# Branch-gate products split into halves around the key norm of a hybrid encoder trunk

### What is the reference?

```python
    if v_first is None:
        v_first = v
    else:
        v = v + (v_first - v) * jax.nn.sigmoid(v_res_logit.astype(f32))
    ...
    kk = heads(k * k_k)
    kk = kk / jnp.sqrt(jnp.sum(kk * kk, axis=-1, keepdims=True) + 1e-12)
    k = k * (1.0 + (a - 1.0) * k_a)
    ...
    bonus = (jnp.sum(rh * kh * r_k, axis=-1, keepdims=True) * vh).reshape(B, S, RWKV_W)
    return ((y + bonus) * g).astype(p.dtype), v_first
...
    gates = jax.nn.sigmoid((gate_p + b_gate[l]).astype(jnp.float32)).astype(x.dtype)
    merged = (gates[:, :, 0] * (o_fox @ p_fox[l])
              + gates[:, :, 1] * (o_dsa @ p_dsa[l])
              + gates[:, :, 2] * (o_rwkv @ p_rwkv[l]))
```

### What was edited?

Gate unit 2 is split: one half stands ahead of the key norm's sum, the other behind it. Gate unit 3 moves from behind the values' transposes to ahead of them. Gate unit 4 is split: one half ahead of the bonus products, one behind. On ScalarE the sigmoid of unit 2 moves ahead of the copies of the transposed values. No product is added or removed.

```diff
@@ TensorE
                         close_bank(ins, f"{l}zv{g}")
+                gate_half(2, 0)
                 need(pe, "masks", 1)
                 need(pe, "ksq", l + 1)
                 b = open_bank(pe, L + "ks")
                 for j in range(4):
                     ins = mm(b[32 * j:32 * j + 32, 0:T], hsel[:, :], kk[:, j, :], start=True, stop=True)
                 close_bank(ins, L + "ks")
-                gate_unit(2)
+                gate_half(2, 1)
                 need(pe, "kinv", l + 1)
                 kb = [open_bank(pe, f"{l}kb{j}") for j in range(4)]
...
                     close_bank(ins, f"{l}kb{j}")
+                gate_unit(3)
                 need(pe, "v_ready", l + 1)
                 for tt in range(NT):
...
                     close_bank(ins, f"{l}vt{tt}")
-                gate_unit(3)
+                gate_half(4, 0)
                 need(pe, "rk_ready", l + 1)
                 for g in range(2):
...
-                gate_unit(4)
+                gate_half(4, 1)
@@ ScalarE
                   scale=DECAY).then_inc(S["exps_ready"], 1)
+                gate_out(2)
                 evac(f"{l}vt0", vt[:, 0, :])
                 evac(f"{l}vt1", vt[:, 1, :])
-                gate_out(2)
                 gate_out(3)
```

### Where does the old version spend its time?

One profiled execution on the slowest core, in us unless ns is written; L12 is line 12 of the kernel. 1 busy time (PEld: TensorE's weight loads), 2 busy tenths in 40 slices (PEclk: granted clock), 3 DMA queues, 4 the chain that ended last, 5 costly groups with the idle time before them and its releaser, 6 DMA issues.

```text
span 1845.2 us, 42797 instructions
## 1 busy us (share of the span) xinstructions
PE 1789.7 (97%) x19752; PEld 1144.8 (62%) x19752; DVE 385.8 (21%) x804; ACT 237.9 (13%) x479; POOL 49.8 (3%) x106
## 2 busy tenths in 40 slices
PE   6999999999999999999799999999999999999998
PEld 5887778788887887778535344353443534435344
DVE  1356242100001456242310101101011010110101
ACT  1424120100001424120100000000000000000001
POOL 3000200000000000200000000000000000000000
PEclk9999999999999999999799999999999999999999
DMA  6442221644424432226699999999999999999991
GB/s 194 160 137 92 94 93 46 220 144 139 174 96 127 141 137 92 94 78 233 245 337 383 379 379 409 365 391 376 376 412 365 392 376 374 412 368 382 379 379 61
DMA packets 123144, 462.67 MB, mean 251 GB/s; under 512 B 9740, under 2 KB 20670, under 8 KB 106590
## 3 DMA queue, kind: packets, MB, share of 16 engines
q1 hardware_dynamic: 122974, 459.99, 65.8%
HBM read 458.92 MB, written 1.05 MB: 249 GB/s over the span
## 4 chain that ended last, share of the span: by engine, by line
PE 96%; DVE 1%; ACT 1%; issue 1%; DMA 1%; SPq 0%; DVEq 0%; ACTq 0%
PE bank L1068 31%; PE bank L394 25%; PE bank L1085 16%; PE bank L967 4%; PE bank L911 3%; PE bank L748 2%; PE bank L867 1%; PE bank L1022 1%; PE bank L1032 1%; PE bank L956 1%; PE bank L701 1%; PE bank L433 1%; PE bank L388 1%; PE bank L380 0%; DMA slot<-in_ffn_w_gate 0%
## 5 line engine op out<-in xcount | busy, mean ns | idle before, releaser
L1068 PE MATMUL bank<-slot,xg 128*32 128x512 f32 (+1 forms) x6144 | 582.0, 539 | 1.6 <-issue 1.5
L394 PE MATMUL bank<-h,slot 128*128 128x256 f32 x2080 | 462.5, 381 | 0.0
L1068 PEld LDWEIGHTS bank<-slot,xg 128*32 128x32 f32 x6144 | 198.7, 110 | 375.2 <-issue 368.8
L394 PEld LDWEIGHTS bank<-h,slot 128*128 128x128 f32 x2080 | 393.2, 191 | 58.5 <-issue 5.7
L1085 PE MATMUL bank<-slot,aT 128*32 128x256 f32 x5376 | 293.0, 379 | 0.0
L1085 PEld LDWEIGHTS bank<-slot,aT 128*32 128x32 f32 x5376 | 174.7, 110 | 118.8 <-issue 6.2
L2237 DVE TENSOR_TENSOR av<-gs,bank 128x512 f32<-128x512 f32 (+1 forms) x48 | 29.8, 621 | 577.0 <-PE bank L1068 575.0
L967 PE MATMUL bank<-hid,slot 128*128 128x256 f32 x352 | 77.0, 379 | 0.9 <-DVE hid L2096 0.9
L967 PEld LDWEIGHTS bank<-hid,slot 128*128 128x128 f32 x352 | 66.8, 190 | 10.3 <-issue 1.2
L1685 ACT ACTIVATE gs<-bank 128x512 f32<-128x512 f32 (+1 forms) x48 | 25.3, 544 | 284.6 <-PE bank L1068 284.5
L1690 ACT ACTIVATE SpT<-bank 128x512 f32<-128x512 f32 x8 | 4.8, 597 | 413.8 <-PE bank L1115 413.8
(11 more groups left out here) (417 smaller groups left out, 1106.1 us busy)
## 6 DMA issues: line engine op xcount, KB each, us to landing
slot<-in_moe_w_gate SPq DMA_DIRECT2D x32, 2048.0 KB, 12.2
slot<-in_moe_w_up SPq DMA_DIRECT2D x32, 2048.0 KB, 16.9
slot<-in_moe_w_down SPq DMA_DIRECT2D x32, 2048.0 KB, 10.3
slot<-in_moe_w_gate SPq DMA_DIRECT2D x32, 1536.0 KB, 8.7
slot<-in_moe_w_up SPq DMA_DIRECT2D x32, 1536.0 KB, 11.0
slot<-in_moe_w_down SPq DMA_DIRECT2D x32, 1536.0 KB, 8.5
slot<-in_w_in SPq DMA_DIRECT2D x20, 2048.0 KB, 8.0
slot<-in_ffn_w_gate SPq DMA_DIRECT2D x5, 2048.0 KB, 7.9
```

The source lines that it names most:

```text
L394: ins = mm(o, w[:, k, c:c + n], rhs[:, k, :], start=k == 0, stop=k == nk - 1)
L1068: ins = mm(o.rearrange("s (b c) -> s b c", c=32), xg[:, g, k, :], strip(w[:, kk, :], p), start=k == 0, stop=k == KD - 1)
```

### How long did it take before?

| what | before |
|---|---|
| median of 3 runs | 1846.56 us (1845.11 to 1847.92) |
| profiled execution: its time, its span | 1847.03 us, 1845.2 us |
| mean granted TensorE clock | 0.989 of full speed |
| TensorE matmul busy | 1789.7 us, 97% |
| TensorE weight load busy | 1144.8 us, 62% |
| VectorE busy | 385.8 us, 21% |
| ScalarE busy | 237.9 us, 13% |
| chain that ended last, TensorE's share | 96% |

### Faster or slower?

About level: a run takes 0.28% less time than it did.

| what | before | changed |
|---|---|---|
| median of 13 runs, us | 1845.11 (1839.77 to 1850.93) | 1839.79 (1835.54 to 1844.20) |
| ratio to before | | 0.9972, 95% interval 0.9960 to 0.9985 |
| profiled execution: its time, its span, us | 1847.03, 1845.2 | 1839.07, 1837.3 |
| mean granted TensorE clock | 0.989 | 0.991 |
| TensorE matmul busy, us | 1789.7 | 1786.4 |

The change makes the kernel 5.2 us faster (2.8 to 7.4 us by the interval). The two profiled executions are 7.9 us apart, more than the change is worth, so the difference has to be taken apart by stage.

What follows compares the result with a forecast made beforehand. TensorE was taken to set the end, holding 96% of the chain of waits. Gains of 2.1 + 1.9 + 1.6 less 0.8 gave 4.8 us off 1846.6: 1841.8 us, range 1839.0 to 1845.0.

Steps and rivals of the forecast that it cites:

- two stretches: Waits filled: layer 0's norm product for the squares, 2.1 us; layer 1's values' transposes for their operand, 1.9 us.
- The clock behind the wait in layer 1: Unit three in layer 1, 8.71 us against 7.07 in layer 0: full clock expected without the idle time, 1.6 us.
- 0.8 us for four more switches: Cost of two more switches between shapes in each layer, estimated at 0.2 us each: 0.8 us.
- The half unit behind the norm's product: Layer 0: kinv's load comes near 159.4 us, still after the reciprocal's end at 158.6; no new wait.
- ScalarE's order: ScalarE sits 4 to 6 us idle between gates, so its new order delays nobody.
- The prediction's way to end slower: Longer issue gaps in block products or clock falls elsewhere, each about 1.6 us or more: about 1848.5 us; slower 0.04.
- The split of unit 4: Bonus product: rk_ready (722.3 us) comes before unit four's halves let it start; no gain counted for this split.

### Why was the prediction right, and where its terms were off?

The forecast was 1841.8 us (1839.0 to 1845.0), 4.8 us under before; measured were 1839.79 us and a ratio of 0.9972, 5.2 us under before.

A stage below is the time in a trace from the second half of gate unit 1 to the first product behind gate unit 4. There is one trace, of one execution, for each of eight kernels: before, changed, and six that have a part of the change.

**The main cause: the gate units fill two stretches in which TensorE, which holds 96% of the chain that ended last, stood idle for an operand.** In layer 0 it waited 2.09 us for the squares of the keys (ScalarE's squares end at 153.35 us, the norm's product starts at 153.45); with half of unit 2 in that place the stage shrank by 2.11 us, and with that split alone by 2.16 us. In layer 1 it waited 1.91 us for VectorE's mixed values; with unit 3 in that place the wait was gone, and with unit 3 alone put back it was there again, 1.94 us. With both filled the two stages are 5.8 us shorter, 1.6 us of it clock. In the timed runs, the kernel with all of the change but unit 3's move was 1.7 us faster than before instead of 5.2 (ratio 0.9991, 0.9977 to 1.0004; the intervals overlap a little). Neither step alone is resolved by time: with unit 2 split the kernel ran 0.5 us faster (3.1 faster to 1.8 slower), with unit 3 moved 1.1 us (4.8 faster to 2.4 slower). Where the gain lies is therefore read from the stages.

**The clock behind the wait in layer 1.** The prediction took 1.6 us for the stretch at 0.52 of full clock, which is nearly all of it at the lower of the two levels, 1.2 instead of 2.4 GHz. In the profiled pair that held: transposes and third unit together take 7.89 us where they took 9.52, from start to start. What it called a consequence is only a frequent one. Of four traces with a wait of 1.90 to 1.95 us in that place, three show the fall (about 1.7 us lost each), and one shows full clock, though TensorE ran the same products in the same order up to there as in one of the three. The wait of 2.09 us in layer 0 had no fall behind it in any of the three traces that have it. A wait of 2.96 us at the norm that opens layer 1 had one in four traces of eight. The 1.6 us are therefore what an execution gains that would have had the fall; the mean gain of this term is likely smaller, by an amount that the timed runs do not fix. The Trainium skill, "TensorE: Matmul & The Clock Gate", section "What's actually happening", says that the window in which the chip judges TensorE's activity is free-running and does not start with the kernel. A wait of 1.9 us that is followed by full clock in one trace and by half clock in three fits that; no run here shows the window itself.

**The term that was mis-sized: 0.8 us for four more switches.** The prediction read it from a half unit of 3.72 us against half of 7.07 us. The cost measured is about 0.1 us in all: with unit 4 split and nothing to fill, the stages were 34.53 and 38.16 us against 34.53 and 38.20 us; with unit 2 split, layer 0 gave back the whole wait, and in layer 1 kinv's product came 0.05 us sooner in the stage where a wait of 0.17 us had been filled. A group's duration in the timeline runs to the modelled end of its last matmul and overlaps the next group, so starts have to be compared with starts, not durations added. Without that term the sum is 5.6 us, and the two stages show 5.8. That the forecast came within 0.4 us of the timed gain is in part luck: a cost that is hardly there stood against a clock term that only some executions give back.

**The half unit behind the norm's product.** The prediction put kinv's product at about 159.4 us, after the reciprocal's end at 158.6, and so saw no new wait. In the changed kernel, whose stage starts 0.49 us sooner, it came at 158.47, the reciprocal having ended at 158.12, with TensorE's matmuls without a gap. The step held, with a margin of 0.35 us instead of 0.8: less work than half a unit behind the norm's product would leave TensorE waiting here.

**ScalarE's order.** The prediction said only that the new order delays nobody. That is true and misses its point: it is what lets the rest gain. Units 2 and 4 share a PSUM bank, and unit 4's first half now stands right behind the transposes. With the old order put back, TensorE waited 2.98 us in each layer for ScalarE's two copies, table load and sigmoids, ran the next half unit in 5.23 and 5.38 us instead of 3.62, and the kernel took 1849.71 us, 3.5 us over the kernel before. Of all that was tried only this turned the gain into a loss. The prediction's way to end slower was longer issue gaps in the block products (6.4 us in six gaps before) and a fall of the clock elsewhere; the six gaps came to 6.0 us, everything behind the second stage took 0.08 us more, and the bank was not named.

**The split of unit 4.** The prediction noted that VectorE's operand comes before the halves let the bonus product start, but priced only the switches. In the kernel before there is nothing to fill. Once unit 3 is ahead of the transposes, the bonus product waits 0.76 us for VectorE's operand in layer 1, and the half unit covers that: with unit 4 whole the stage is 1.06 us longer, 0.79 us of it that wait. This is read from the traces of two kernels; the timed runs do not resolve it. So the three moves are not a sum of three gains, as the second makes the wait that the third fills.

**What the runs leave open.** Why a wait of 2.09 us in layer 0 never had a fall of the clock behind it and one of 1.9 us in layer 1 mostly had: no run varied the length of either wait, and the one that halved the unit ahead of the second left the fall there. Also the executions of one kernel are up to 11 us apart, of which the traces name the product behind the norm of layer 1 (3.69 us at full clock, up to 6.61 us with a fall) and the start of the stage in layer 0 (143.30 to 147.68 us in eight traces), whose own cause was not followed.

### What carries over to other kernels?

Where one engine ends the chain, list its waits by the operand that ends each and place independent work, in pieces about as long as the wait or a little longer, ahead of each; then follow the pieces' buffers, since a piece moved up needs its bank emptied earlier, and an in-order engine that empties it must have that step ahead of whatever it would otherwise wait for. Moving work out of one gap may open the next one behind it, so the gaps of a stage are filled together, and their worth is read from start to start of an unchanged mark in the traces when it is smaller than the scatter of the times.

### What did the runs show of the hardware?

- Waits of TensorE of about 2 to 3 us can be followed by some microseconds at half clock, and the same wait in the same place has the fall behind it in one trace and not in another: three of four traces at 1.9 us, four of eight at 2.96 us, two of two at 2.98 us. A single profile of a change can therefore be off by 1.5 to 3 us in either direction for each such place; here the two profiled executions were 7.9 us apart where the timed runs gave 5.2.
- A switch of ScalarE between function tables cost 1.32 us from the end of the copies to the first sigmoid (copies end at 168.38 us, load at 168.40, sigmoid at 169.70). The Trainium skill, "ScalarE: Activation LUTs", section "What ACT_TABLE_LOAD costs", has about 1283 ns for the load, which this trace confirms with 1.28 us, and about 1380 ns of draining on top of it, of which this trace shows nothing: the 1.32 us are all that stands between the copies and the sigmoid.
- Splitting a product of 32 matmuls into two of 16 around another product cost nothing that the stages show around the bonus product (34.53 us with and without it) and about 0.12 us around the norm's product of layer 1.
